# A hybrid decoder layer with experts: w_down of the last fixed tile goes into the buffers of its own gate weights

### What does this kernel compute?

```
hn = rms_norm(h, norm_ffn_g)                      # 1024 tokens x 1024, float32
# routing: top-1 of 4 groups, then top-2 of its 8 experts, sorted by expert
hg = lax.ragged_dot(xs, w_gate, sizes)            # w_gate, w_up: 32 x 1024 x 512
hu = lax.ragged_dot(xs, w_up, sizes)
ys = lax.ragged_dot(jax.nn.silu(hg) * hu, w_down, sizes)   # w_down: 32 x 512 x 1024
ys = ys * gates
out = h + zeros.at[tok].add(ys)
```

### What does the change do?

The last fixed tile's two w_down chunks are loaded into slots 0 and 1 of `ew_raw`, each as soon as TensorE has used that slot's gate weights of the same tile, with semaphores of their own. ScalarE rounds them ahead of the copy of tile 31's result rows, VectorE makes their remainders ahead of `actT_lo` of tile 32, and TensorE reads them from slots 0 and 1. Tiles beyond it, where there are any, wait for `dn_used` before they load and count one load less in `ew_in` of the down chunks.

```diff
+        last_down_in = [sem("last_down_in0"), sem("last_down_in1")]
...
-        def by_row(ew, c):
+        def by_row(ew, c, slot=None):
 
-            return ew[:, c, :].rearrange("p (k n) -> p k n", n=F if c < 4 else D)
+            return ew[:, c if slot is None else slot, :].rearrange("p (k n) -> p k n", n=F if c < 4 else D)
+
+        def down_slot(i, c):
+
+            return c if isinstance(i, int) and i == NE else GU + c
...
             load_down(NE - 1, NE - 1)
-            load_down(NE, first_over)
+            for c in range(DN):
+                sp.wait_ge(gu_used, GU * NE + c + 1)
+                sp.dma_start(by_row(ew_raw, GU + c, c), expert_chunk(first_over, GU + c)).then_inc(last_down_in[c], 16)
 
             def load_more(o, _):
                 weights = sp.value_load(eidi[0:1, 1, bass.ds(o, 1)], min_val=0, max_val=NE - 1)
+                sp.wait_ge(dn_used, DN * (o + NE))
...
-            def split_down(i, chunks=(0, 1)):
+            def split_down(i, chunks=(0, 1), behind_fixed=False):
 
                 for c in chunks:
-                    act.wait_ge(ew_in[GU + c], 16 * i + 16)
-                    copy(ew_hi[:, GU + c, :], ew_raw[:, GU + c, :]).then_inc(dn_hi_done, 1)
+                    if isinstance(i, int) and i == NE:
+                        act.wait_ge(last_down_in[c], 16)
+                    else:
+                        act.wait_ge(ew_in[GU + c], 16 * i if behind_fixed else 16 * i + 16)
+                    copy(ew_hi[:, down_slot(i, c), :], ew_raw[:, down_slot(i, c), :]).then_inc(dn_hi_done, 1)
...
             overlapped(NE)
+            split_down(NE)
             act.wait_ge(y_out[1], 16 * (NE // 2 - 1))
             y_from_psum(NE - 1, 1)
             hid_out(NE)
-            split_down(NE)
...
-                    dve.tensor_tensor(ew_lo[:, GU + c, :], ew_raw[:, GU + c, :], ew_hi[:, GU + c, :].bitcast(F32),
+                    slot = down_slot(i, c)
+                    dve.tensor_tensor(ew_lo[:, slot, :], ew_raw[:, slot, :], ew_hi[:, slot, :].bitcast(F32),
                                       ALU.subtract).then_inc(dn_lo_done, 1)
...
             turn_rows(NE + 1)
+            split_down(NE)
             hid_out(NE)
-            split_down(NE)
...
-                            pe.matmul(bank(6 + b), actT_hi[:, kk, :], by_row(w, GU + kk // 2)[:, kk % 2, cols],
+                            pe.matmul(bank(6 + b), actT_hi[:, kk, :],
+                                      by_row(w, GU + kk // 2, down_slot(i, kk // 2))[:, kk % 2, cols],
                                       start=(kk == 0 and w is ew_hi), stop=False)
...
-                                        by_row(ew_hi, GU + kk // 2)[:, kk % 2, BANK * b:BANK * b + BANK],
+                                        by_row(ew_hi, GU + kk // 2, down_slot(i, kk // 2))[:, kk % 2,
+                                                                                            BANK * b:BANK * b + BANK],
```

More of the change, by code:

```diff
@@ L1001, in more @@
                 turn_rows(o + NE + 1)
-                split_down(o + NE)
+                split_down(o + NE, behind_fixed=True)
                 hid_out(o + NE)
```

### What did one profiled run look like?

The page is one execution under the profiler, slowest core; times in us unless marked ns, Lnnn a source line. Parts: engine busy times, 40 slices in busy tenths (PEclk is TensorE's granted clock), DMA queues, the critical chain, the costliest instruction groups (busy, mean ns, idle before and its releaser), DMA issues.

```text
span 1211.5 us, 15242 instructions
## 1 busy us (share of the span) xinstructions
PE 1097.8 (91%) x5364; PEld 898.1 (74%) x5365; DVE 826.1 (68%) x799; ACT 666.1 (55%) x805; POOL 363.0 (30%) x448
## 2 busy tenths in 40 slices
PE   5999999979997899974999999999999999999940
PEld 3888888856885677862788888888888888888830
DVE  5413136665666544449698889888899898898816
ACT  5322122034576433223578778787787887787720
POOL 4028129950175444101022222122222112222200
PEclk7999999995998999996999999999999999999975
DMA  8211110030001010134799999999999999999729
GB/s 283 79 53 44 52 52 9 1 139 17 19 18 36 19 35 18 71 131 150 292 372 375 380 397 389 383 412 384 401 399 387 391 380 384 370 369 363 279 93 401
DMA packets 67612, 267.38 MB, mean 221 GB/s; under 512 B 16112, under 2 KB 16752, under 8 KB 50672
## 3 DMA queue, kind: packets, MB, share of 16 engines
q1 hardware_dynamic: 56624, 245.82, 53.0%
q0 software_dynamic: 9792, 16.80, 3.7%
q10 hardware_dynamic: 1152, 4.19, 0.9%
HBM read 259.96 MB, written 25.69 MB: 236 GB/s over the span
## 4 chain that ended last, share of the span: by engine, by line
PE 82%; DVE 7%; POOL 4%; ACT 3%; DMA 3%; issue 2%; POOLq 0%; SPq 0%; ACTq 0%; DVEq 0%
PE ps L1585 12%; PE ps L1587 12%; PE ps L1586 12%; PE ps L1755 10%; PE ps L1459 7%; PE ps L1760 5%; PE ps L1469 5%; PE ps L1471 5%; PE ps L1470 5%; PE ps L1550 4%; PE ps L1580 2%; POOL rp L578 1%; POOL inv L540 1%; PE ps L1682 1%; ACT ew_hi L726 1%
## 5 line engine op out<-in xcount | busy, mean ns | idle before, releaser
L726 ACT ACTIVATE ew_hi<-ew_raw 128x2048 fp32r<-128x2048 f32 x198 | 374.0, 1914 | 83.5 <-DMA ew_raw<-in_expert_w_up 45.9
L1368 DVE TENSOR_TENSOR ew_lo<-ew_raw,ew_hi 128x2048 fp32r<-128x2048 f32 x132 | 296.6, 2288 | 32.8 <-ACT ew_hi L726 32.0
L1585 PE MATMUL ps<-ew_hi,xT_hi 128*128 128x512 f32 x528 | 209.2, 396 | 2.9 <-DVE xT_lo L1385 1.5
L1587 PE MATMUL ps<-ew_hi,xT_lo 128*128 128x512 f32 x528 | 206.4, 391 | 0.0
L1586 PE MATMUL ps<-ew_lo,xT_hi 128*128 128x512 f32 x528 | 206.4, 391 | 0.0
L1375 DVE TENSOR_TENSOR ew_lo<-ew_raw,ew_hi 128x2048 fp32r<-128x2048 f32 x66 | 150.0, 2290 | 18.9 <-ACT ew_hi L726 18.3
L662 POOL COPY idx<-slots 128x1 int32 (+1 forms) x33 | 41.2, 1250 | 288.5 <-ACT y L726 288.5
L1469 PE MATMUL ps<-w_hi,hn_lo 128*128 128x512 f32 x320 | 126.4, 395 | 1.2 <-DVE w_lo L1052 1.2
L1471 PE MATMUL ps<-w_hi,hn_hi 128*128 128x512 f32 x320 | 125.5, 392 | 0.0
L1470 PE MATMUL ps<-w_lo,hn_hi 128*128 128x512 f32 x320 | 125.5, 392 | 0.0
L1585 PEld LDWEIGHTS ps<-ew_hi,xT_hi 128*128 128x128 f32 x528 | 99.5, 188 | 23.1 <-DVE xT_lo L1385 1.7
(11 more groups left out here) (261 smaller groups left out, 1875.7 us busy)
## 6 DMA issues: line engine op xcount, KB each, us to landing
ew_raw<-in_expert_w_gate SPq DMA_DIRECT2D x66, 1024.0 KB, 7.7
ew_raw<-in_expert_w_up SPq DMA_DIRECT2D x66, 1024.0 KB, 8.7
ew_raw<-in_expert_w_down SPq DMA_DIRECT2D x66, 1024.0 KB, 7.1
w_raw<-in_w_in SPq DMA_DIRECT2D x40, 256.0 KB, 2.7
yin<-expert_rows SPq DMA_DIRECT2D x8, 1024.0 KB, 12.1
xin<-in_x SPq DMA_DIRECT2D x8, 512.0 KB, 8.1
wo_raw<-in_w_out SPq DMA_DIRECT2D x1, 4096.0 KB, 13.2
h<-in_x SPq DMA_DIRECT2D x8, 512.0 KB, 3.3
```

Source lines behind the costliest of these rows:

```text
L726: return nc.scalar.activation(dst, src, ACT.Copy)
L1368: dve.tensor_tensor(ew_lo[:, c, :], ew_raw[:, c, :], ew_hi[:, c, :].bitcast(F32), ALU.subtract)\
L1585: pe.matmul(dst, hi, w_hi, start=first, stop=False)
L1587: return pe.matmul(dst, lo, w_hi, start=False, stop=last)
```

### How long did it take before?

| what | value |
|---|---|
| median of three runs | 1210.86 us (1208.42 to 1212.71) |
| profiled execution, its own time | 1213.26 us |
| its span | 1211.5 us |
| gate and up of tile 32 on TensorE | 1137.31 to 1148.23 us |
| down of tile 31 on TensorE | 1149.10 us to about 1154.6 us |
| down of tile 32 on TensorE | 1162.89 to about 1171.0 us |
| mean of one ScalarE rounding of a chunk (L726, `ew_hi`) | 1.914 us, x198 |
| mean of one VectorE remainder of a w_down chunk (L1375, `ew_lo`) | 2.290 us, x66 |
| granted TensorE clock, 1130 to 1154 us | 1.00 |
| granted TensorE clock, 1154 to 1163 us | 0.71 |

### What happened to the run time?

The kernel now needs 0.67% less time.

| | before | after |
|---|---|---|
| median | 1212.88 us (8 runs, 1208.42 to 1213.41) | 1203.09 us (8 runs, 1201.83 to 1207.82) |
| span of the profiled execution | 1211.5 us | 1201.3 us |
| ratio of the times, 95% interval | | 0.9933 (0.9915 to 0.9951) |

The kernel became faster by 0.67%. On 1212.88 us the ratio is 8.1 us (1212.88 x 0.0067), with 5.9 to 10.3 us at the ends of the interval; the means of the same runs (1212.19 and 1204.09 us) lie 8.1 us apart, the medians 9.8 us.

The account below looks back on a forecast made before the run. The prediction held the end of the expert stage bound by a serial chain: down(31), w_down load, halves, down(32). Taking out load and halves and keeping the clock up gave 9.3 us: 1210.86 - 9.3 = 1201.6 us, range 1198.8 to 1205.2 us.

Parts of the forecast that it names:

- The start of down(32): End of the expert stage: down(32) waits last for `actT_hi` and starts at about 1156.25 us, TensorE idle about 1.3 us.
- The clock: At down(32): granted clock stays up, 3.64 + 1.83 = 5.47 us; if it fell, 2.7 us lost, 1204.3 us.
- with 6 us in hand on the loads: Last w_down loads: gate slots free at about 1140 and 1143 us, 4.8 us each, loaded by about 1148 us.
- The way to a slower kernel: Late loads make ScalarE's queue hold back y(31) and `actT_hi`, say 12 us, about 1213.5 us; chance of slower 0.01.
- The sum: Whole kernel: down(32) ends at about 1161.7 us, 9.3 us earlier, what follows moves up unchanged; 1210.86 - 9.3 = 1201.6 us.

### Why was the prediction right?

**The main cause.** TensorE no longer waits for the load of the last tile's w_down and for its halves, the rounded part that ScalarE makes and the remainder that VectorE makes. Before, load and halves stood one behind the other between the w_down products of the last two tiles, down(31) and down(32); now the load runs during gate and up of tile 32, and the halves are made in a hole of ScalarE's queue. From the first matmul of down(31) to the last of down(32) the kernel took 21.9 us before and 12.9 us after, and the whole kernel went from 1212.88 to 1203.09 us.

**Both parts are needed.** With the load moved alone, and the halves still made behind the copy of tile 31's result rows and behind `actT_hi`, that stretch took 19.45 us (2.5 us of the 9.0 us). With the halves moved ahead alone, and the load where it was, it took 24.24 us, 2.3 us more than before, because ScalarE, which works through its queue in order, stood 8.55 us before a load that had not landed. Both runs agreed within 0.3 us with what had been worked out from the traces before they ran (19.5 and 24 us).

**The start of down(32).** The forecast was that `actT_hi`, the rounded input of down(32), would be its last condition and TensorE idle for about 1.3 us. The trace has 1.27 us; in the kernel before it was 7.88 us. This part of the gain is 6.6 us.

**The clock.** The forecast was that in so short an idle time the granted clock stays up, so that the 24 matmuls of down(32) take 5.47 us and not 8.13 us. It stayed at 1.00, and they took 5.74 us. The missing 0.27 us is a term that was sized too small: the first 16 matmuls took 3.91 us. The forecast took over the 3.64 us of down(31), but these are counted from the end of the matmul ahead of them, with which the first of them overlaps: a matmul's record is 0.39 us long, and they start 0.227 us apart. Behind a pause nothing overlaps, and the second matmul came 0.30 us after the first. In all, the clock gave 2.4 us (6.30 to 3.91 us for the 16 matmuls). Filling TensorE's wait with unused matmuls shows its price by itself. Added to the kernel with the load moved alone, they made the stretch 2.0 us shorter at an unchanged start of down(32), although the second remainder came 0.2 us late. Added to the kernel before, they made it only 1.4 us shorter, as down(32) started 0.3 us later and waited another 0.6 us for the second remainder. Keeping the clock up therefore gives its full 2.4 us only once the weights are early.

At the fallen clock (granted 0.50) the matmuls of 512 columns in down(32) of the kernel before start 0.43 us apart, at full clock 0.227 us. The Trainium skill, "TensorE: Matmul & The Clock Gate", section "Wait — 56ns, not 53.3ns?", gives 426.7 ns at 1.2 GHz and 215.7 ns at 2.4 GHz. The trace agrees at the lower of the two levels and is 5% longer at the upper one; the sum used the measured distances.

**A step that missed.** The prediction had both chunks of w_down loaded by about 1148 us, at 4.8 us each, and wrote "with 6 us in hand on the loads". Its own figures do not give 6 us: ScalarE was to be free for the halves from 1150.2 us, 2.2 us after that. The 4.8 us are those of the first of two loads issued with the DMA engines free; the second of that pair took 6.7 us from issue to landing. In the kernel after, the two took 7.3 and 7.8 us, issued while other loads were under way. The first was issued at 1139.0 us and landed at 1146.3 us, the second at 1141.8 and 1149.6 us; ScalarE took them up at 1148.95 and 1150.8 us. That is a margin of 1.2 us for the second, and 0.89 us of idle time before the copy of y comes on top. The way to a slower kernel, loads that hold up ScalarE's queue, was thus nearer than it was said to be. It cost nothing here, which is the luck of a margin that had not been worked out; that a late load does cost time is shown by the kernel with the halves moved ahead alone.

**The sum.** It had 9.3 us; the stretch shows 9.0 us, and the ratio of the times 8.1 us with an interval of 5.9 to 10.3 us. The spans of the two profiled executions differ by 10.2 us, of which 1.1 us arose ahead of the change, where the two kernels do the same. The time after, 1203.09 us, is 1.5 us over the forecast of 1201.6 us. Of that, 0.3 us is the shortfall of the stretch. The forecast started from 1210.86 us, the median of three runs of the kernel before, which became 1212.88 us with eight; this shift of 2.0 us is larger than the whole remainder, so the remainder can't be told from the scatter of the runs.

### What carries over to other kernels?

At the end of a pipelined loop the steady order no longer fits: buffers whose next tenant never comes are free, and a load that had to wait for its own buffer can go there. Moving the load is only half of it; the engine that prepares the data must have it ahead of the waits in its in-order queue, and only where the data has surely landed, or everything behind is held up. Count the clock as a second price of a long wait of TensorE, but only as far as the data for the matmuls behind it can keep up with the full clock.

### What did the runs show of the hardware that was not expected?

The time from TensorE's last matmul to the fall of the granted clock was not the same from run to run. Before, TensorE stopped at 1155.0 us, and 0.89 in the stretch 1157 to 1158 us places the fall at about 1157.8 us, if it went from 1.00 to 0.50 in one step (0.89 = 0.78 x 1.00 + 0.22 x 0.50): 2.8 us. Worked out in the same way it was 3.6 us in the kernel with the load moved alone (stopped at 1154.0 us, 0.82 in 1157 to 1158 us) and 2.0 us in the kernel with the halves moved ahead alone (stopped at 1156.1 us, 0.53 in 1158 to 1159 us). In the kernel after, TensorE stopped at 1160.9 us behind down(32), and the clock was 1.00 to 1163 us and 0.50 from there: 2.1 us. The stretch of the kernel with the halves moved ahead alone, and two of the kernel after:

```profile
1158.00:1159.00 1.00, 0.00 (x0) 0.00 (x0) 0.00 (x0) 0.00 (x0) 0.00 (x0) 0.53 1.02 422
```

```profile
1162.00:1163.00 1.00, 0.00 (x0) 0.00 (x0) 0.00 (x0) 0.01 (x1) 0.18 (x1) 1.00 0.00 0
1163.00:1164.00 1.00, 0.00 (x0) 0.00 (x0) 0.00 (x0) 0.00 (x0) 0.91 (x1) 0.50 0.00 0
```

The idle 1.27 us ahead of down(32) in the kernel after is shorter than all four, but by less than the one trace of before had suggested.

The 1 MB loads of the last w_down took from 4.8 to 7.8 us from issue to landing: 4.8 us and 6.7 us for two issued 1.0 us apart with the DMA engines free (before), 7.3 and 7.8 us for two issued 2.8 us apart behind other loads (after). The times to landing of the w_down loads, in the kernel before of all four of tiles 31 and 32, in the kernel after of the two of tile 32:

```profile
DMA to landing us min/median/max: 4.8/5.6/6.7
```

```profile
DMA to landing us min/median/max: 7.3/7.6/7.8
```
